# The value mix of a recurrent scan: two buffers, and its work on VectorE in three groups inside the step

## The edit

`mix`, `mix_high`, `mix_low` and `mix_rough` get two buffers each, picked by the parity of the tile; the three staging pieces of 128 x 1024 for the output weight make room and two of the mix buffers serve in their place. GpSimd makes the difference of rows before it subtracts from the scores of the next tile, not after. VectorE's mix moves from the end of the step into it: two blocks after level 1, three after level 2, three after level 3, in each case behind the scores of the next tile and ahead of the next level's mask. ScalarE's split of the mix goes ahead of its copy of `xs`. GpSimd waits for a few more stores of the phase before, once, ahead of the first difference.

```diff
-        mix_high = nc.alloc_sbuf_tensor_at("a3_mix_high", [P, NB, P], FP22, offset=place)
-        place = nc.sbuf_base
-        mix = sb("mix", [P, NB, P])
-        mix_low = nc.alloc_sbuf_tensor_at("a3_mix_low", [P, NB, P], FP22, offset=place)
-        mix_rough = sb("mix_rough", [P, NB, P], BF16)
+        mix_high = [nc.alloc_sbuf_tensor_at("a3_mix_high0", [P, NB, P], FP22, offset=place), sb("mix_high1", [P, NB, P], FP22)]
+        mix, mix_low = [], []
+        for i in range(2):
+            place = nc.sbuf_base
+            mix.append(sb(f"mix{i}", [P, NB, P]))
+            mix_low.append(nc.alloc_sbuf_tensor_at(f"a3_mix_low{i}", [P, NB, P], FP22, offset=place))
+        mix_rough = [sb(f"mix_rough{i}", [P, NB, P], BF16) for i in range(2)]
...
-        piece = [sb(f"piece{i}", [P, D]) for i in range(3)]
...
+        MIX_AT = {1: range(0, 2), 2: range(2, 5), 3: range(5, NB)}
...
@@ scalar @@
+                if t + 1 < PRE:
+                    split_mix(t + 1)
                 if t < TILES:
                     act.wait_ge(x_filled, t + 1)
                     take(t, xs, x_ready)
-                if t + 1 < PRE:
-                    split_mix(t + 1)
...
@@ gpsimd @@
-                wait(pool, v_filled, t * 2)
-                nc.gpsimd.tensor_tensor(mix[:, :, :], x_rows[:, :, 0:P], x_rows[:, :, 1:P + 1], ALU.subtract).then_inc(dx_ready, 1)
+                wait(pool, v_filled, (t - 1) * 2)
+                nc.gpsimd.tensor_tensor(mix[t % 2][:, :, :], x_rows[:, :, 0:P], x_rows[:, :, 1:P + 1], ALU.subtract).then_inc(dx_ready, 1)
...
+                if t + 1 < PRE:
+                    make_dx(t + 1)
                 if t < T:
                     negate(t + 1)
-                if t + 1 < PRE:
-                    make_dx(t + 1)
...
             pool.wait_ge(early.gmul_stored, 16 * FULL)
+            pool.wait_ge(early.gadd_stored, 16 * FULL)
+            for i in range(2):
+                pool.wait_ge(early.v_stored[i], 16 * ((FULL + 1 - i) // 2))
...
@@ vector @@
-            def mix_rows(t):
+            def mix_rows(t, js=range(NB)):
 
                 dve.wait_ge(dx_ready, t + 1)
-                for j in range(NB):
-                    last = nc.vector.scalar_tensor_tensor(out=mix[:, j, :], in0=mix[:, j, :], scalar=mu[:, 3, j:j + 1],
+                for j in js:
+                    last = nc.vector.scalar_tensor_tensor(out=mix[t % 2][:, j, :], in0=mix[t % 2][:, j, :], scalar=mu[:, 3, j:j + 1],
                                                           in1=x_rows[:, j, 1:P + 1], op0=ALU.mult, op1=ALU.add)
-                last.then_inc(mix_ready, 1)
+                if js[-1] == NB - 1:
+                    last.then_inc(mix_ready, 1)
...
+                    if t + 1 < PRE and l in MIX_AT:
+                        mix_rows(t + 1, MIX_AT[l])
...
                 if t < TILES:
                     take_residual(t)
-                    if t + 1 < PRE:
-                        mix_rows(t + 1)
                     take_corrected(t)
```

More of the change, by code:

```diff
@@ L1252, in phase_a3 @@
         FIRST_V_SLOTS = (7, 23)
+        MIX_AT = {1: range(0, 2), 2: range(2, 5), 3: range(5, NB)}
         FULL_RS, FULL_SA, FULL_O, FULL_P = (0, 8), (8, 10), (12, 16), (17, 20)
         SCORE_SLOTS = (3, 7, 11, 15)
-        rooms = [a[:, :, :].rearrange("p j t -> p (j t)") for a in (fac_sb, fac_k, fac_a[1 - T % 2], sc[:, 0, 0:HH, :], sc[:, 0, HH:NH, :])] + piece
+        rooms = [a[:, :, :].rearrange("p j t -> p (j t)") for a in (fac_sb, fac_k, fac_a[1 - T % 2], sc[:, 0, 0:HH, :], sc[:, 0, HH:NH, :], mix[0], mix[1])]
         w_src = io["a_w_out"][0].rearrange("(j p) n -> p j n", p=P)
@@ L1639, in values @@
                 out, cols = pch[h][:, :], slice(h * HALF, (h + 1) * HALF)
-                nc.tensor.matmul(out, mix_rough[:, j, :], wv_low[:, j, cols], start=(j == 0), stop=False)
-                nc.tensor.matmul(out, mix_high[:, j, :], wv[:, j, cols], start=False, stop=False)
-                last = nc.tensor.matmul(out, mix_low[:, j, :], wv[:, j, cols], start=False, stop=(j == NB - 1))
+                nc.tensor.matmul(out, mix_rough[t % 2][:, j, :], wv_low[:, j, cols], start=(j == 0), stop=False)
+                nc.tensor.matmul(out, mix_high[t % 2][:, j, :], wv[:, j, cols], start=False, stop=False)
+                last = nc.tensor.matmul(out, mix_low[t % 2][:, j, :], wv[:, j, cols], start=False, stop=(j == NB - 1))
                 if j == NB - 1:
@@ L1723, in split_mix @@
                 act.wait_ge(mix_ready, t + 1)
-                wait(act, v_filled, t * 2)
-                nc.scalar.copy(mix_high[:, :, :], mix[:, :, :]).then_inc(high_ready, 1)
+                wait(act, v_filled, (t - 1) * 2)
+                nc.scalar.copy(mix_high[t % 2][:, :, :], mix[t % 2][:, :, :]).then_inc(high_ready, 1)
                 act.wait_ge(high_ready, t + 1)
-                nc.scalar.copy(mix_rough[:, :, :], mix_high[:, :, :].bitcast(F32)).then_inc(rough_ready, 1)
+                nc.scalar.copy(mix_rough[t % 2][:, :, :], mix_high[t % 2][:, :, :].bitcast(F32)).then_inc(rough_ready, 1)
             def take(c, dst, ready, scale=1.0):
@@ L1835, in step @@
                     pool.wait_ge(high_ready, t + 1)
-                    nc.gpsimd.tensor_tensor(mix_low[:, :, :], mix[:, :, :], mix_high[:, :, :].bitcast(F32), ALU.subtract).then_inc(low_part_ready, 1)
+                    nc.gpsimd.tensor_tensor(mix_low[t % 2][:, :, :], mix[t % 2][:, :, :], mix_high[t % 2][:, :, :].bitcast(F32), ALU.subtract).then_inc(low_part_ready, 1)
+                if t + 1 < PRE:
+                    make_dx(t + 1)
                 if t < T:
                     negate(t + 1)
-                if t + 1 < PRE:
-                    make_dx(t + 1)
                 if t == SAMPLE:
```

## The computation

```python
xprev = jnp.concatenate([shift0[:, None, :].astype(x.dtype), x[:, :-1]], axis=1)
dx = xprev - x
xr, xw, xk, xv, xa, xg = (x + dx * mu[j] for j in range(6))
v = xv @ w_in[2]
...
def step(S, inp):
    r_t, w_t, k_t, v_t, kk_t, a_t = inp
    sa = jnp.einsum('bhvk,bhk->bhv', S, -kk_t)
    S = (S * w_t[:, :, None, :] + sa[..., None] * (kk_t * a_t)[:, :, None, :]
         + v_t[..., None] * k_t[:, :, None, :])
    return S, jnp.einsum('bhvk,bhk->bhv', S, r_t)
s_fin, o = lax.scan(step, wkv0.astype(jnp.float32), (tm(r_h), tm(w_h), tm(k_h), tm(v_h), tm(kk), tm(a_h)))
```

## Baseline

| | before |
|---|---|
| time, median of 3 (lowest to highest) | 1700.27 us (1697.09 to 1703.81) |
| time of the profiled execution | 1698.51 us |
| its span, slowest core (all 8) | 1696.6 us (1675.6 to 1696.6) |
| TensorE busy | 1432.5 us, 84% of the span |
| VectorE busy | 1114.3 us, 66% |
| ScalarE busy | 867.6 us, 51% |
| GpSimd busy | 402.1 us, 24% |
| from 576 to 1070 us: TensorE / VectorE / ScalarE / GpSimd busy | 433.27 / 360.31 / 250.64 / 193.57 us of 494 |
| granted clock of TensorE in that stretch | 0.96 |

### One profiled run, no edit

The page is one execution under the profiler, slowest core; times in us unless marked ns, Lnnn a source line. Parts: engine busy times, 40 slices in busy tenths (PEclk is TensorE's granted clock), DMA queues, the critical chain, the costliest instruction groups (busy, mean ns, idle before and its releaser), DMA issues. The chain is left out here.

```text
span 1696.6 us, 45062 instructions; the slowest of 8 cores (1675.6 to 1696.6 us)
## 1 busy us (share of the span) xinstructions
PE 1432.5 (84%) x19096; PEld 1063.7 (63%) x19096; DVE 1114.3 (66%) x1969; ACT 867.6 (51%) x1710; POOL 402.1 (24%) x306
## 2 busy tenths in 40 slices
PE   4899999999579598888988888978875899588788
PEld 3566666655335477776777777767764456466645
DVE  5888888866577567667677777655646443446553
ACT  5777777655562454454544554423433324445443
POOL 1111111101046333333333344133321222000020
PEclk8999999999789799999999999966997899699899
DMA  7354444365962622222233222243344810732251
GB/s 212 111 198 149 148 150 148 134 232 190 286 199 103 175 88 77 77 78 77 77 86 89 81 77 78 81 133 95 114 152 154 267 56 26 232 117 65 73 193 43
DMA packets 132959, 217.25 MB, mean 128 GB/s; under 512 B 53740, under 2 KB 55564, under 8 KB 132760
## 3 DMA queue, kind: packets, MB, share of 16 engines
q1 hardware_dynamic: 132760, 214.39, 39.5%
HBM read 152.48 MB, written 61.88 MB: 126 GB/s over the span
## 5 line engine op out<-in xcount | busy, mean ns | idle before, releaser
L1715 ACT CAST a_tu<-a_pm 128x512 f16<-128x512 f32 (+1 forms) x198 | 114.9, 581 | 237.1 <-PE a_pu L1500 232.2
L1814 POOL TENSOR_TENSOR a_sc<-a_sc,masks 128x512 f32<-128x512 f32 (+1 forms) x68 | 95.4, 1404 | 328.0 <-DVE a_sc L1873 328.0
L1924 DVE TENSOR_TENSOR a_mp<-a_pm,masks 128x512 f16<-128x512 f32 (+1 forms) x198 | 127.3, 669 | 62.1 <-PE a_pm L1486 62.0
L1873 DVE TENSOR_TENSOR a_sc<-a_psc,masks 128x512 f32<-128x512 f32 (+1 forms) x130 | 80.5, 661 | 132.6 <-PE a_psc L1465 96.9
L828 PE MATMUL a_pk<-a_wk,a_mix_high 128*128 128x512 f32 x256 | 146.3, 572 | 1.6 <-ACT a_ks L595 1.6
L666 POOL TENSOR_TENSOR a_rn<-a_clip,a_minus_half 128x8 f32<-128x8 f32 x34 | 55.7, 1637 | 384.7 <-DVE a_clip L730 384.7
L1498 PE MATMUL a_pm<-a_tu,a_mp 128*128 128x64 f16 (+1 forms) x1584 | 123.3, 197 | 25.6 <-DVE a_mp L1924 24.9
L1498 PEld LDWEIGHTS a_pm<-a_tu,a_mp 128*128 128x128 f16 (+1 forms) x1584 | 102.8, 100 | 64.7 <-DVE a_mp L1924 39.5
L1500 PE MATMUL a_pu<-a_mp,a_tu 128*128 128x64 f16 (+1 forms) x1584 | 121.8, 196 | 0.0
L1641 PE MATMUL a_pch<-wv,a_mix_high 128*128 128x512 f32 x208 | 121.6, 584 | 0.0
L1715 ACT CAST a_tu<-a_pu 128x512 f16<-128x512 f32 (+1 forms) x198 | 116.4, 588 | 0.0
(11 more groups left out here) (462 smaller groups left out, 4267.8 us busy)
## 6 DMA issues: line engine op xcount, KB each, us to landing
factors<-a_stage SPq DMA_DIRECT2D x110, 256.0 KB, 2.6
a_wr<-in_a_w_in SPq DMA_DIRECT2D x8, 2048.0 KB, 10.9
a_xs<-in_x_tiles SPq DMA_DIRECT2D x20, 516.0 KB, 4.8
tok_k<-a_kh SPq DMA_DIRECT2D x34, 256.0 KB, 3.5
tok_b<-a_bh SPq DMA_DIRECT2D x34, 256.0 KB, 4.1
early_fac_a<-factors SPq DMA_DIRECT2D x17, 512.0 KB, 4.4
early_fac_sb<-factors SPq DMA_DIRECT2D x17, 512.0 KB, 4.4
early_fac_k<-factors SPq DMA_DIRECT2D x17, 512.0 KB, 5.6
```

Source lines behind the costliest of these rows:

```text
L1715: last = nc.scalar.copy(half_cols(tu[t % 2][0:w, group[g], i, 0:w], b, i), src)
L1814: nc.gpsimd.tensor_tensor(a, a, m["ident"][0:w, 0:w].unsqueeze(1).to_broadcast([w, 4, w]), ALU.subtract).then_inc(nega_ready, 1)
L1873: nc.vector.tensor_tensor(sc[0:w, 0:2 + t % 2:1 + t % 2, 4 * q + e:4 * q + 4:2, 0:w], score_bank(t, q)[e][0:w, :].rearrange("p (i k c) -> ...
L1924: nc.vector.tensor_tensor(half_cols(mp[l][0:w, group[g], 0:w], b, 1), pm[g][0:w, 0:HH * w // 2].rearrange("p (h n c) -> p h n c", h=HH, c= ...
```

## A guess before measuring

TensorE, busiest and running its queue in order, was taken to set the step by its waits. Minus 25 (step's end), plus 26, plus about 25 (collision) gave near 1725 us; the prediction was 1724, between 1696 and 1746.

## Timing with the edit

The edit cost 2.6% of the run time.

The changed kernel is slower: ratio of times to the kernel before 1.0256, 95% interval 1.0194 to 1.0319. That is about 44 us on 1701.2 us, the median of the five executions of the kernel before beside which it ran. Three of the changed kernel's five executions, in which the cores of one die or of both ran at a granted clock of 0.79 to 0.85, are left out; the other two took 1744.64 and 1751.25 us.

What follows compares the result with a forecast made beforehand.

Steps and rivals of the forecast that it cites:

- The end of the step: At each step's end, TensorE's waits of 1.95 and about 0.2 us fall away: about 2.1 us a step, 25 in all.
- The operations of the mix: Between scores and mask of levels 2, 3 and 4, eight operations at about 0.27 us back to back add 2.2 us.
- paid nearly whole: TensorE already waits on the mask of levels 2 to 4, so work put ahead of it costs nearly its full length.
- The collision with GpSimd: In all three levels each mix group likely waits about 1 us for GpSimd's subtraction: 2 to 3 us a step, 25 to 35 in all.
- Some 3 us once: In step 0 the second tile's rows aren't loaded yet when VectorE wants them, costing some 3 us once.
- GpSimd's difference going first: In GpSimd's step, making the difference of rows first only delays a subtraction that has slack.
- The strongest way to the other side: GpSimd yields and the first group hides behind value products: 2.1 us a step gained against 1.5 paid, 1692 us.

## Review

### Why the prediction was right in kind and short in size

The main cause of the measured outcome: VectorE's mix was moved to between the taking of the next tile's scores and the next mask, a place for which TensorE waits, and there every group meets GpSimd's subtraction, which starts as soon as those scores are taken. On core 2, the slowest after the change, a step grew from 40.30 to 44.99 us. With the mix and ScalarE's split put back at the end of the step, and all the rest of the change kept, the ratio to the kernel before was 0.9999. With the mix left in the new place and only GpSimd's subtraction made to wait until the mix was through, it was 1.0000. With the mix ahead of the scores, it was 0.9866.

Below, the stretch behind a level runs from the scores that VectorE takes after that level to the next ones, and behind level 3 to the residuals at the step's end.

Slower was forecast, 1724 us in a range of 1696 to 1746; the ratio of 1.0256 makes it about 1745, at the range's very edge, 44 us longer rather than 24. Term by term, in us a step on core 2:

- The end of the step was forecast to give 2.1, the length of its two waits. It gave 2.35 (3.9 at the last of its twelve ends), so the number held, but not by the account given, and in part by luck. TensorE's waits of 1.95 and about 0.2 us fell away, and so did a fall of the granted clock to 0.50 behind them, which had stretched the 64 products with `xs` to 3.56 us; they now take 2.08. Of these 3.6 us, about 1.3 were lost again at once before or within the next scores: one step shows 0.29 us of waiting for the factors' load and 0.86 us of another wait, in which nothing is seen to hold TensorE.
- The operations of the mix were forecast at 2.2, paid nearly whole. They cost 2.12: 0.54, 0.79 and 0.79 in the three levels, read from the run in which GpSimd waits for the mix. This held.
- The collision with GpSimd, about 1 us for each group, was priced at "2 to 3 us a step, 25 to 35 us in all", and then put into the sum as "about 25". It is 3.03: the stretches behind levels 1 and 3 are 1.01 us shorter with GpSimd held back (6.20 to 5.19, 11.01 to 10.00), and so is the one behind level 2 where the clock doesn't fall (7.06, on core 4, to 6.05). In twelve steps that is 36 us, 11 more than the sum had. The mechanism was right; the term was sized at the low end.
- The step that failed is what the sum left out: TensorE's clock. It took each wait at its length ("paid nearly whole"), but the waits near 2.5 us were often followed by 3 us at a granted clock of 0.50. On core 2 the stretch behind level 2 averages 8.46 us where it is 7.06 without the fall, and the one behind level 3 has 0.29 us of it: 1.7 a step, 19 us in eleven steps. On core 4, by the same reading, the fall comes in about half of the steps, and costs 0.8 a step; over all eight cores the mean is 1.25, 14 us in eleven steps. With GpSimd held back there is none in these two stretches, on any core. In part these falls take the place of those at the step's end: from the first of these steps to the last core 4 is granted 0.97 on average in both kernels, and core 2 0.97 before and 0.95 after.
- Some 3 us once, for rows that would not yet have been loaded in step 0, were forecast and not paid: that step's first group followed the scores with no wait and took 1.63 us, as in later steps.
- That GpSimd's difference going first does no harm held: with the mix at the end it waited 65.6 us for the rows, at no cost in time.

For core 2 these terms make -29.7 for the twelve ends, + 25.4 for the operations, + 36.4 for the collision and + 18.6 for the clock. With 2.4 more for the stretch behind level 0 that is 53 us in all. Its span grew from 1683.3 to 1742.6, 59 us, and what is left was not followed up. The slowest core grew less, 1696.6 to 1742.6, since it was another one before; core 4, slowest before, grew by 45.6 us. How often the clock falls, and so a part of the loss, differs from core to core.

The strongest way to the other side in the forecast, that GpSimd yields and the first group hides behind value products, did not come: GpSimd's pass held VectorE in every level. The forecast of 1692 us for it put what would be left at 1.5 us paid a step; the run with GpSimd's subtraction held back, and so without the collision, shows 2.1 paid, and ends at a ratio of 1.0000.

The Trainium skill, page "TensorE: Matmul & The Clock Gate", section "Why this matters for your kernels", advises against idle gaps between bursts of products, and speaks of longer ones than the waits here. In the kernel before, waits of 1.95 and 0.22 us at the step's end were followed by a fall to 0.50, and the 64 products behind them took 3.56 us; in the changed kernel, without these waits, the same 64 took 2.08 us.

### What to carry to other kernels

A slot inside a chain isn't free because the engine idles nearby: put the extra work ahead of the wait in which it idles, not behind it, between the datum that it waited for and the one that others wait for. Where VectorE and GpSimd both go on behind the same operation, and both read two operands from SBUF, look for spans on VectorE that end just after one on GpSimd and are longer than elsewhere; then order the two, the one on the path first. And price a wait of TensorE by its length and by the granted clock of the stretch behind it.

### What the runs showed of the hardware that was not expected

- The fall of the granted clock is not told by one wait. In the changed kernel a wait of 2.47 us behind the second group of the mix was followed by 3 us at 0.50, and one of 2.46 us behind the third group, 8.6 us later, by none. On core 2 the stretch with the first was lengthened in every one of eleven steps, the second in two.
- A meeting with GpSimd falls on one operation of a group: in the changed kernel 37 of the mix's 104 operations took 1271 to 1371 ns, and the other 67 at most 343 ns. It isn't always the whole pass that is waited for: with the subtraction held back, VectorE's first blocks took 0.85 us and not 0.68 where they began near the end of one.
